# Latent attention by head pairs, half the sums inverted on ScalarE, and the halo prepared one stage earlier

## The diff under test

The units go through the heads in pairs: chunk c of both heads of a pair, then chunk c + 1. In odd chunks the sums of both heads are inverted on ScalarE, by one Ln for each and one Exp for both; in even chunks VectorE's reciprocal stays. The own tokens are scaled within the first two pairs. During the last pair the halo tokens are loaded by SyncE's queue in eight pieces and scaled on GpSimd, and the bias is loaded; so buffers live to other ends (phase 3.5). The halo's projections become 512 wide, and the first query projection is recorded behind keys, values and halo.

```diff
-        for h in range(8):
-            for c in range(4):
+        for j in range(4):
+            for h, c in [(2 * j + e, c) for c in range(4) for e in range(2)]:
...
-                if h == 0:
-                    act(rr[ri][hy, :], PS(ab)[hs, :], AF.Ln, [("ps", ab)], [("rr", ri)])
-                    act(rr[ri][hy, :], rr[ri][hy, :], AF.Exp, [("rr", ri)], [("rr", ri)], scale=-1.0)
+                def scale_y(e_, ab_):
+                    hy_ = (HA, HB)[e_]
+                    tt("dve", Qe[j][hy_, cs], PS(ab_)[hy_, :], R[hy_, :], ALU.mult,
+                       [("ps", ab_), ("rr", e_)], [("Qe", j, c, 0), ("Qe", j, c, 1)])
+                if c % 2 == 1:
+                    act(R[hy, :], PS(ab)[hs, :], AF.Ln, [("ps", ab)], [("rr", e)])
+                    if e == 1:
+                        act(R, R, AF.Exp, [("rr", 0), ("rr", 1)], [("rr", 0), ("rr", 1)], scale=-1.0)
+                        scale_y(0, u_acc[(h - 1, c)])
+                        scale_y(1, ab)
                 else:
-                    S.op("dve", lambda e_, ri=ri, ab=ab, hy=hy, hs=hs: e_.reciprocal(out=rr[ri][hy, :], in_=PS(ab)[hs, :]),
-                         reads=[("ps", ab)], writes=[("rr", ri)])
-                tt("dve", Qe[j][hy, cs], PS(ab)[hy, :], rr[ri][hy, :], ALU.mult,
-                   [("ps", ab), ("rr", ri)], [("Qe", j, c, 0), ("Qe", j, c, 1)])
+                    S.op("dve", lambda e_, ab=ab, hy=hy, hs=hs: e_.reciprocal(out=R[hy, :], in_=PS(ab)[hs, :]),
+                         reads=[("ps", ab)], writes=[("rr", e)])
+                    scale_y(e, ab)
...
+        def late_loads():
+            halo_load(0)
+            halo_load(1)
+            for sel, base in ((0, 255), (1, 127)):
...
+        def halo_load(kc):
+            S.dma("sp", xh[kc % 2].rearrange("p (q b) -> p q b", b=128), xs_d[128 * kc:128 * kc + 128, :].rearrange(
+                "p (q a b) -> p q a b", a=2, b=128)[:, :, 0, :], ("xh", kc % 2), writes=[("xh", kc % 2)])
+
+        def halo_step(kc):
+            xb = xh[kc % 2]
+            xk = ("xh", kc % 2)
+            tt("pool", xb, xb, rh.rearrange("p q b -> p (q b)"), ALU.mult, [xk] + [("rh", G) for G in range(4)], [xk])
+            ts("pool", hx[:, kc, :], xb, gm1[:, kc:kc + 1], sh1[:, kc:kc + 1], ALU.mult, ALU.add,
+               [xk, "gm1", ("mod", 0), ("mod", 1)], [("hx", kc)])
+            if kc + 2 < 8:
+                halo_load(kc + 2)
...
-                if first and c == 2:
+                if first and c == 0 and h == 6:
+                    late_loads()
+                if first and c == 3:
                     ada_piece(4 + h)
                     pe_t[0] += 0.8
-                if first and c in (1, 3):
-                    ho_step(2 * h + c // 2)
+                if first and h < 4:
+                    ho_step(2 * c + h % 2 + 8 * (h // 2))
+                if first and h >= 6:
+                    halo_step(2 * c + h % 2)
...
                 if last:
-                    dve_t[0] = max(dve_t[0], pe_t[0]) + (0.8 if h == 0 else 4.1)
+                    dve_t[0] = max(dve_t[0], pe_t[0]) + (4.1 if c % 2 == 0 else 1.5 * (h % 2))
...
-        def halo_h(G):
...
-        def halo_mm(G):
...
+        def halo_mm(P):
+            pb = 4 + P % 2
             for kc in range(8):
-                mm(PS(pb)[:, 0:256], wkv2[:, kc, 0:128], h_[:, kc, :], kc == 0, kc == 7, [slot_key(s), hk_], [("ps", pb)])
+                mm(PS(pb)[:, :], wkv2[:, kc, 0:128], hx[:, kc, 512 * P:512 * P + 512], kc == 0, kc == 7,
+                   [slot_key(s), ("hx", kc)], [("ps", pb)])
...
         S.capture()
-        for kc in range(8):
-            S.dma("pool", xh[:, kc, :, :], xs_d[128 * kc:128 * kc + 128, :].rearrange(
-                "p (q a b) -> p q a b", a=2, b=128)[:, :, 0, :], "xh", writes=["xh"], group=True)
-        qs_project(0)
         s = RING.slot(PI_KSVS)
...
-        for G in range(4):
-            halo_h(G)
-            halo_mm(G)
+        for P in range(2):
+            halo_mm(P)
...
         ts("dve", hones, ones_bf[:, 0:64], s0, None, ALU.mult, None, ["ones_bf", "hv"], ["hones"])
+        qs_project(0)
         S.arrange()
```

More of the change, by code:

```diff
@@ L571, in build_program @@
         S.dma("pool", ident_bf, ident_d, "c9", writes=["ident"])
-        o_mask = A.alloc(3 * 128 * 2, 0, 3, "masks")
+        o_mask = A.alloc(3 * 128 * 2, 0, 3.5, "masks")
         masks = V(o_mask, BF16, 3 * 128, [3, 128])
@@ L659, in build_program @@
         o_kvn = A.alloc(S_LEN * 2, 1, 3, "kvn")
-        o_K = [A.alloc(2 * S_LEN * 2, 1 + 2 * b, 3, "K%d Kpe%d" % (b, b)) for b in range(2)]
+        o_K = [A.alloc(2 * S_LEN * 2, 1 + 2 * b, 3 + 0.5 * b, "K%d Kpe%d" % (b, b)) for b in range(2)]
         kvn = V(o_kvn, BF16, S_LEN)
@@ L679, in build_program @@
         tq = [V(o_qt + 4096 + 2048 * i, F32, 512) for i in range(2)]
-        o_rh = A.alloc(8 * 128 * 4, 1, 4, "rh")
+        o_rh = A.alloc(8 * 128 * 4, 1, 3.5, "rh")
         rh = V(o_rh, F32, 8 * 128, [8, 128])
@@ L687, in build_program @@
         o_Qe = A.alloc(4 * T * 2, 1, 5, "Qe")
-        o_Qo = A.alloc(2 * T * 2, 1, 3, "Qo")
+        o_Qo = A.alloc(2 * T * 2, 1, 3.5, "Qo")
         Qe = [V(o_Qe + i * T * 2, BF16, T) for i in range(4)]
@@ L698, in rstd_of @@
             act(dst, dst, AF.Exp, [key], [key], scale=-0.5)
-        o_V = [A.alloc(32 * 192 * 2, 1 + 2 * b, 3, "V%d" % b) for b in range(2)]
+        o_V = [A.alloc(32 * 192 * 2, 1 + 2 * b, 3 + 0.5 * b, "V%d" % b) for b in range(2)]
         Vb = [V(o_V[b], BF16, 32 * 192, [32, 192]) for b in range(2)]
@@ L946, in build_program @@
         NP = 3
-        o_P = A.alloc(NP * 1024 * 2, 3, 3, "P")
-        o_rr = A.alloc(512 * 4, 3, 3, "rr")
+        o_P = A.alloc(NP * 1024 * 2, 3, 3.5, "P")
+        o_rr = A.alloc(512 * 4, 3, 3.5, "rr")
         Pt = [V(o_P + i * 2048, BF16, 1024) for i in range(NP)]
@@ L1008, in mla_back @@
                 cs = slice(512 * c, 512 * c + 512)
-                ri = 0
                 hy, hs = ((HA, HB), (HB, HA))[e]
-                if h == 0:
-                    act(rr[ri][hy, :], PS(ab)[hs, :], AF.Ln, [("ps", ab)], [("rr", ri)])
-                    act(rr[ri][hy, :], rr[ri][hy, :], AF.Exp, [("rr", ri)], [("rr", ri)], scale=-1.0)
-                else:
-                    S.op("dve", lambda e_, ri=ri, ab=ab, hy=hy, hs=hs: e_.reciprocal(out=rr[ri][hy, :], in_=PS(ab)[hs, :]),
-                         reads=[("ps", ab)], writes=[("rr", ri)])
-                tt("dve", Qe[j][hy, cs], PS(ab)[hy, :], rr[ri][hy, :], ALU.mult,
-                   [("ps", ab), ("rr", ri)], [("Qe", j, c, 0), ("Qe", j, c, 1)])
+                R = rr[0]
+                def scale_y(e_, ab_):
[8 more added lines that the diff above has]
+                        scale_y(1, ab)
+                else:
+                    S.op("dve", lambda e_, ab=ab, hy=hy, hs=hs: e_.reciprocal(out=R[hy, :], in_=PS(ab)[hs, :]),
+                         reads=[("ps", ab)], writes=[("rr", e)])
+                    scale_y(e, ab)
         steps = []
@@ L1035, in do_step @@
             fn()
+        o_bias = A.alloc(2 * 16 * 128 * 2, 3.5, 4, "bias8")
+        bias8 = V(o_bias, BF16, 2 * 16 * 128, [2, 16, 128])
+        o_xh = A.alloc(2 * 1024 * 4, 3.5, 3.5, "xh")
+        xh = [V(o_xh + i * 4096, F32, 1024) for i in range(2)]
+        o_hx = A.alloc(8 * 1024 * 2, 3.5, 4, "hx")
+        hx = V(o_hx, BF16, 8 * 1024, [8, 1024])
+        o_halo = A.alloc(2 * 8 * 128 * 2, 4, 4, "khalo vhalo")
+        khalo = V(o_halo, BF16, 8 * 128)
+        vhalo = V(o_halo + 8 * 128 * 2, BF16, 8 * 128, [8, 128])
+        def late_loads():
+            halo_load(0)
+            halo_load(1)
+            for sel, base in ((0, 255), (1, 127)):
+                for hq in range(4):
+                    src = bass.AP(scr_d.tensor, base - 127 + 4 * hq * 384, [[1, 128], [384, 4], [1, 128]])
+                    S.dma("pool", bias8[:, sel, 4 * hq:4 * hq + 4, :], src, "c12", reads=["scr"], writes=["bias8"],
+                          group=True)
+        def halo_load(kc):
[9 more added lines that the diff above has]
+                halo_load(kc + 2)
         for k in range(len(units) + 2):
@@ L1060, in build_program @@
         cp("dve", sh2b, modT[:, 24:32], ["mod2"], ["sh2b"])
[L1062 to L1076, removed]
-        def halo_h(G):
[L1079 to L1082, removed]
-            for kc in range(8):
-                act(hx[G % 2][:, kc, :], htmp[:, kc, :, :].rearrange("p a b -> p (a b)"), AF.Identity,
-                    [("htmp", 0), ("htmp", 1), "gm1", ("mod", 0), ("mod", 1)], [("hx", G % 2)], scale=gm1[:, kc:kc + 1], bias=sh1[:, kc:kc + 1])
@@ L1087, in halo_mm @@
-        def halo_mm(G):
-            h_ = hx[G % 2]
-            hk_ = ("hx", G % 2)
-            pb = 4 + G % 2
-            for kc in range(8):
-                mm(PS(pb)[:, 0:256], wkv2[:, kc, 0:128], h_[:, kc, :], kc == 0, kc == 7, [slot_key(s), hk_], [("ps", pb)])
-            for q in range(2):
-                for kc in range(8):
```

(13 more changed lines are left out.)

## What the kernel has to compute

```
# latent attention, per block of 128 queries
s = (einsum('bqhd,bkhd->bhqk', q_nope, k_nope) + einsum('bqhd,bkd->bhqk', q_pe, k_pe)) * scale
p = softmax(where(k_idx <= q_idx, s, -inf));  y_mla = einsum('bhqk,bkhd->bqhd', p, v)

# sliding attention: the previous block of 128 keys and the own one, T5 bias, a sink in the sum
kb, vb = band(k), band(v)                       # concatenate([prev, own])
s = einsum('bnqhgd,bnkhd->bnhgqk', qb, kb) * 64**-0.5 + bias
p = softmax(concatenate([where(mask, s, -inf), sink]))[..., :-1]
y_swa = einsum('bnhgqk,bnkhd->bnqhgd', p, vb)

merged = sigmoid(gl_a + b) * (y_mla @ w_o_mla) + sigmoid(gl_b + b) * (y_swa @ w_o_swa)
```

## Baseline

| | |
|---|---|
| median time | 1440.6 us |
| the profiled execution: its own time, its span | 1440.23 us, 1438.7 us |
| busy share of the span: TensorE, VectorE, ScalarE, GpSimd | 90%, 47%, 46%, 12% |
| reciprocals on VectorE (L1015) | 28, 3354 ns each, 93.9 us busy |
| ScalarE activations of 128x512 f32 out of SBUF (with 5 forms), mean | 701 ns |
| chain that ended last: PE, ACT, DVE, issue, DMA | 78%, 7%, 5%, 4%, 4% |
| granted clock 240 to 300, 396 to 432, 504 to 540 us | 1.00, 0.72, 0.83 |
| the DMA that ends the wait for the halo tokens | 30.8 us from issue to landing |

### Its profile

How to read it: one execution, slowest core, us unless ns; L and a number is a source line. 1 busy time by engine, 2 the same in 40 slices (tenths; PEclk the granted TensorE clock), 3 DMA queues, 4 the chain that set the end, 5 groups by cost and what they waited for, 6 DMA issues and landing times.

```text
span 1438.7 us, 20438 instructions; the slowest of 8 cores (1427.6 to 1438.7 us)
## 1 busy us (share of the span) xinstructions
PE 1294.7 (90%) x7026; PEld 590.7 (41%) x7026; DVE 681.7 (47%) x886; ACT 664.1 (46%) x915; POOL 179.4 (12%) x166
## 2 busy tenths in 40 slices
PE   0778799989969957999999999999999999999996
PEld 0533344434424425232244444444444444444443
DVE  2669466766774424333322222475443443444356
ACT  0387689967839815866822222334203202302332
POOL 2000401122202221000033232000000000000000
PEclk9999799999979988899999999999999999999998
DMA  9972822323201291302234332359104303100014
GB/s 167 213 107 30 162 52 59 59 60 59 59 0 30 34 84 14 38 1 26 76 68 44 34 43 43 88 118 147 30 1 65 53 0 59 30 1 1 1 59 176
DMA packets 95252, 86.12 MB, mean 60 GB/s; under 512 B 44960, under 2 KB 79824, under 8 KB 95056
## 3 DMA queue, kind: packets, MB, share of 16 engines
q0 software_dynamic: 80960, 53.12, 27.8%
q1 hardware_dynamic: 14192, 31.70, 6.8%
HBM read 127.15 MB, written 8.41 MB: 94 GB/s over the span
## 4 chain that ended last, share of the span: by engine, by line
PE 78%; ACT 7%; DVE 5%; issue 4%; DMA 4%; POOL 1%; SPq 1%; another core or an unknown queue 1%; ACTq 0%; DVEq 0%; POOLq 0%
PE psb L452 78%; ACT arena L457 7%; DVE arena L461 2%; DMA arena<-xs 1%; DMA arena<-ada_w 1%; DMA arena<-eoh 1%; DVE arena L477 1%; DVE arena L473 1%; POOL arena L275 1%; SPq L275 1%; DVE arena L469 0%; ACTq L314 0%; ACT L457 0%; DVEq L314 0%
## 5 line engine op out<-in xcount | busy, mean ns | idle before, releaser
L452 PE MATMUL psb<-arena 128*128 128x512 bf16 (+9 forms) x7026 | 1294.7, 344 | 132.7 <-ACT arena L457 41.1
L452 PEld LDWEIGHTS psb<-arena 128*128 128x128 bf16 (+4 forms) x7026 | 590.7, 101 | 836.4 <-issue 315.3
L457 ACT ACTIVATE arena<-psb 128x1024 bf16<-128x1024 f32 (+3 forms) x465 | 362.2, 829 | 143.7 <-PE psb L452 139.8
L457 ACT ACTIVATE arena<-psb,arena 128x512 f32<-128x512 f32 x220 | 150.6, 687 | 463.1 <-PE psb L452 398.8
L461 DVE TENSOR_TENSOR arena<-psb,arena 128x512 f32<-128x512 f32 (+4 forms) x228 | 148.0, 661 | 270.3 <-ACT arena L457 181.1
L461 DVE TENSOR_TENSOR arena<-arena 128x512 bf16<-128x512 f32 (+4 forms) x184 | 135.1, 736 | 162.1 <-ACT arena L457 139.5
L457 ACT ACTIVATE arena<-arena 128x512 f32<-128x512 f32 (+5 forms) x224 | 154.1, 701 | 120.6 <-DVE arena L473 69.2
L473 DVE SCALAR_TENSOR_TENSOR arena<-psb,arena 128x512 f32<-128x512 f32 x160 | 120.1, 750 | 138.8 <-PE psb L452 138.4
L477 DVE CAST arena<-psb 64x512 bf16<-64x512 f32 (+2 forms) x132 | 88.3, 673 | 102.1 <-PE psb L452 96.8
L1015 DVE RECIPROCAL arena<-psb 64x512 f32<-64x512 f32 x28 | 93.9, 3354 | 56.6 <-PE psb L452 55.7
L461 POOL TENSOR_TENSOR arena<-arena 128x512 bf16<-128x512 f32 (+1 forms) x48 | 78.1, 1627 | 188.4 <-DVE arena L461 185.4
(11 more groups left out here) (14 smaller groups left out, 30.4 us busy)
## 6 DMA issues: line engine op xcount, KB each, us to landing
arena<-w_ff POOLq DMA_DIRECT2D x16, 1024.0 KB, 9.1
arena<-ada_w POOLq DMA_DIRECT2D x12, 1024.0 KB, 20.1
arena<-xo SPq DMA_DIRECT2D x16, 512.0 KB, 6.3
arena<-xo SPq DMA_DIRECT2D x4, 2048.0 KB, 8.4
out<-arena SPq DMA_DIRECT2D x16, 512.0 KB, 2.8
arena<-xo POOLq DMA_DIRECT2D x4, 1024.0 KB, 32.2
arena<-xs POOLq DMA_DIRECT2D x4, 1024.0 KB, 30.8
arena<-win POOLq DMA_DIRECT2D x16, 256.0 KB, 4.9
```

What stands on the lines that cost most here:

```text
L452: S.op("pe", lambda e: e.matmul(out, lhsT=lhsT, rhs=rhs, start=start, stop=stop), reads=R, writes=Wr, sig=sig, cost=cost_of("pe", out, lhsT))
L457: S.op("act", lambda e: e.activation(out=out, in_=in_, func=func, **kw), reads=R, writes=Wr, cost=cost_of("act", out))
```

## Timing with the edit

The edit saved 3.1% of the run time.

The changed kernel takes 1395.63 us (median of 3 runs, 1394.54 to 1396.05); its ratio to the kernel before is 0.9686, 95% interval 0.9658 to 0.9715. That is 45 us less; 1400 us, 1383 to 1418, were forecast. The profiled execution spans 1394.0 us against 1438.7.

The account below looks back on a forecast made before the run. TensorE was taken to set the pace while fed, with most gain where it isn't: 1440.6 - 25 (pair boundaries) - 20 (step into sliding attention) + 5 (ScalarE), about 1400 us, range 1383 to 1418.

Parts of the forecast that it names:

- the bursts of key and query building at the pair boundaries: Latent attention, 315.0 to 326.6 and 403.8 to 424.6 us: VectorE's leftover builds make TensorE wait; expected gain 25 us.
- the step into sliding attention: From 503.7 to 576.9 us: halo and bias come in the last pair, scaled on GpSimd; expected gain 20 us.
- 5 us given back through ScalarE: Latent attention: 16 more Ln and Exp instructions, 11 us, delay softmax exponentials on nearly full ScalarE; about 5 us charged.
- longer free stretches for VectorE: Latent attention: pairs' chunks leave VectorE longer free stretches, helping leave no builds over at boundaries; within the 25 us.
- count of matmuls in the two bursts: At two pair boundaries: about 10 and 16 matmuls are real work, 2 and 3.5 us; about 27 us waiting and low clock.
- 22 us of large gaps: Step into sliding attention: TensorE idles 2.7, 13.0 and 6.7 us; 4 us left, 2 us counted for higher clock.
- the three gaps: Step's idle of 2.7, 13.0, 6.7 us: halo load, its ScalarE scaling, last building of previous keys and values.
- query projections to cover VectorE's work: Step into sliding attention: TensorE's query projections can run over VectorE's work there; part of the 20 us.
- The rival way to 1442 us: Odd chunks each stall TensorE 3 us (24 us), late GpSimd halo scaling leaves the second gap; no separate chance given.

Follow-up runs that it names:

- step's part alone: Changed kernel with the earlier loop, head by head with 28 VectorE reciprocals; halo and bias still loaded and scaled in the last pair: 1414.46 us, ratio 0.9806.
- attention's part alone: Kernel before plus pairs' order, half the sums on ScalarE, own tokens scaled in the first two pairs; halo and bias stay in the step: 1428.41 us, ratio 0.9904.

## Looking back

### Why the prediction was right

The forecast of 1400 us had three terms: 25 us from the bursts of key and query building at the pair boundaries, 20 us from the step into sliding attention, and 5 us given back through ScalarE. The kernel went from 1440.6 to 1395.6 us: 20.1 us came in the latent attention, 22.3 in the step, and 2.8, which weren't forecast, in the sliding attention behind it.

- Main cause, first half: VectorE's time in the latent attention. Twelve of 28 reciprocals, 3.35 us each, left VectorE for ScalarE, and the keys and queries of the next pair were then built in time. With the new step and the heads one after the other, the kernel took 1414.5 us with 28 reciprocals on VectorE, with the bursts still there, and 1397.0 us with 16 and no bursts: 17.5 us. In the pairs' order, with all 32 sums put back on VectorE, it took 1442.8 us, with bursts of 14, 22 and 30 us at the boundaries; its attention is then 28.9 us longer than in the kernel before.
- The prediction also counted on longer free stretches for VectorE from the pairs' order. That isn't borne out: 1397.0 us head by head against 1395.6 us by pairs is no measurable difference, as waits move from one place to another.
- The size of this term: the prediction said 25 less 5, and the attention is 20.1 us shorter. The parts of it differ a little. The three later pairs fell from 259.1 to 241.8 us, by 17.3 us. TensorE's waits on ScalarE rose there by 6.2 us (4.8 to 11.0), so the gain before that charge is about 23.5 and not 25; its waits on VectorE fell there from 22.6 to 5.9 us and not to nothing, since some builds still hold it inside the pairs, for up to 1.7 us each. The other 2.8 us came in the first pair, where a wait of 5.2 us on adaLN weights (`ada_w`) no longer occurs: the change uses them in the first head's chunk 3 and not 2, six chunks into the attention and not two. The prediction didn't name it, so that the sum of this term came out so close is in part luck. Its count of matmuls in the two bursts, about 10 and 16, is 8 and 18 in the trace, the same in all.
- The charge of 5 us for ScalarE held by the count of before and after: TensorE's waits on it in the whole attention rose from 9.0 to 14.1 us. With the pairs' order and no sum on ScalarE they were 5.5 us, so the sums' own share may be larger, up to 8.6 us; in that kernel TensorE waited 51.3 us for VectorE, which hides waits on ScalarE, and no run settles it. That the sums cost so little is in two instructions: a Ln of 64x512 took 0.59 us and one Exp for both heads 0.63, 1.8 us of ScalarE for two sums, where two reciprocals take 6.7 us of VectorE.
- Main cause, second half: the wait for the halo's load. The prediction took the step as 73 us with 22 us of large gaps, of which 4 would stay. Counted from the attention's last matmul it went from 76.7 to 54.4 us; the gaps of 13.0 and 6.7 us are gone and 2.4 and 1.5 us stay. With the step's part alone the kernel took 1414.5 us, its step 54.2 us: this gain doesn't hang on VectorE's relief. With only the loads of halo and bias moved into the last pair and the scaling left in the step, the step was 56.3 us and the kernel took 1400.3: the load was the wait, and the scaling on GpSimd adds 1.9 us to the step's gain.
- The prediction read the three gaps as the load, its scaling on ScalarE and the last building of keys and values. The load is in the second: within its 13.0 us VectorE waited 12.2 us for the halo tokens. The first, 2.7 us, stood behind the last reciprocal of the attention. The prediction also wanted query projections to cover VectorE's work; recording the first one behind the keys plays no part in that, since the list scheduler gives every engine of the changed kernel the same order of instructions either way.
- The two parts alone bring 13.5 and 27.4 us, 40.9 of 45. By the stages of the profiled executions, 2.6 us of what is missing lie in the first pair; the attention's start, which varies by 3 us between them, holds as much again. The attention's part alone pays 5.7 us in the first pair for a copy of rotary key rows that head 1 now needs at once. Putting the copies first in their queue changed nothing (1429.5 us). In the changed kernel the buffers lie otherwise, the weights are issued later, and the copies land in 3.9 instead of 9.7 us. The page DMA: Bandwidth & Descriptors of the Trainium skill (Issuing engines are not separate DMA queues) says that transfers from all queues run on the same 16 engines and interleave; the traces fit that, with those two landings, and no run here moved the weights by themselves.
- The rival way to 1442 us needed ScalarE to stall TensorE by 3 us in each odd chunk. The longest wait on ScalarE was 1.2 us.

### What to carry to other kernels

Where one engine alone is steadily busy, look for the short stretches in which it waits in a chain of small pieces: what is worth changing is the off-path engine that falls behind there, and its cost is paid once more in a lower clock (0.50 from 410 to 425 us here). A load that only depends on inputs, and that a stage waits for, belongs a stage earlier; moving its arithmetic as well may be needless when the stage has enough work of its own to hide it. When buffers change their lifetimes, the placement can change too, and with it when unrelated loads start: compare those before adding up parts.

### What was not expected

- TensorE waits of 5 to 6 us came into or went out of the first pair without being aimed at: one on `ada_w` in the kernel before (5.2 us), one on copies inside SBUF with the attention's part alone (5.7 us), neither in the changed kernel. The change itself uses `ada_w` later (in chunk 3 and not 2 of a head), which removes the first; with the step's part alone, which uses it in chunk 2, it was gone too, the quickest of these loads landing in 12.7 and not 19.1 us. So the buffers' placement and the times of the loads have a part in it; placement by itself was not tested.
- Three 256 KB copies took 3.9 us from issue to landing, or 10 us when 3 MB of loads on another queue had been issued 1.6 to 1.7 us earlier, wherever in their own queue they stood.
- The sliding attention, whose own instructions the change doesn't touch, became 2.8 us shorter; the granted clock in its first 105 us is 1.00 instead of 0.97. It is 1.0 to 4.3 us shorter in all five kernels with the loads moved into the last pair, and in the one with the attention's part alone it is not, at 0.97 again.
